# Reading tile 2's routed sums back from DRAM: the four copies issued by SyncE behind the last down weights instead of by GpSimd

## The chip, the core and the metric

The kernel runs on one core of a Trainium2 chip, in float32. The metric is the time of the program on the device in microseconds. The core has five engines with a queue each: TensorE (PE, matrix products), VectorE (DVE), ScalarE (ACT), GpSimd (POOL) and SyncE (SP, which only issues transfers). Sixteen DMA engines move the data. They are fed by the copies that SyncE issues (in the profile the queue q1, hardware_dynamic) and by those that GpSimd issues (q0, software_dynamic).

## The reference: what is computed

One inference step of a two-layer encoder on 272 prompt tokens (16 learned ones and 256 given) and 32 sample tokens, 1024 channels each:

```
layer 0: x = LN(ALPHA*x + hybrid_mixer(x));  x = LN(ALPHA*x + moe(x))
layer 1: x = LN(ALPHA*x + pool_mixer(x));    x = LN(ALPHA*x + moe(x))

moe(x):  scores = sigmoid(x @ router_w); of 8 groups of experts the best 4,
         in them the best 8 of 64 experts for each token, weights scaled to sum 2.5
         routed = sum over the 8 chosen: weight * (silu(x @ gate_e) * (x @ up_e)) @ down_e
         shared = (silu(x @ sh_gate) * (x @ sh_up)) @ sh_down
         return routed + shared
```

Each expert has gate and up weights of 1024 x 256 and down weights of 256 x 1024, 3 MB in all, 192 MB for the 64 experts of a layer. Every layer streams all of them through the on-chip memory once.

## The kernel before, in words

**Tiles.** The 304 tokens lie in `x` as three tiles of 128, 128 and 64 partitions. Tile 2 holds the last 16 prompt tokens in rows 0 to 15 and the 32 sample tokens in rows 32 to 63.

**The expert loop.** A layer has 64 experts in 32 pairs. One turn of the loop handles one pair; this text numbers them 0 to 31. Each expert gets 64 slots for the tokens routed to it (a count above 64 would bring another round; the input here needs one). A turn consists of: the gate and up products of its pair from gathered tokens (L983); the down products of the pair before it (`down_pair`, L936); a transpose of the hidden values (L886); the matrices that place the slots (L995); for three quarters of the turns the gather of later tokens (L902); and the sums of an earlier pair, in which a 0/1 matrix brings the slots back to their tokens (L930), with VectorE adding the bank to `x` (L1731). In most turns these sums cover tiles 0 and 1 only (4 banks). In the last turns of a round (`last` and `m >= QUAD`) they cover tile 2 as well (6 banks). Behind the loop stands a closing `place_add` of six banks for turn 31, whose sums VectorE adds in `add_sums(..., END_SUM_BANKS, True)`: in the order tile 0, 1, 2 of the first half of the channels, then tile 0, 1, 2 of the second.

**Tile 2 by way of DRAM.** For the other turns tile 2's part goes another way. GpSimd adds the two parts of the pair's output into `sent` (L757) and scatters its rows with an indirect copy to a table in DRAM, `tail_slots` (L760): 8 slots for each of 64 tokens, since each token has exactly 8 experts. There are 28 such sends in a round. After the last, GpSimd reads the table back into `xg_own` (L773), a buffer whose last gathered tokens are used up by then. Four copies do it: for each half of the 8 slots, one to 16 partitions (256 KB) and one to 32 partitions (512 KB), the first half of the slots on partitions 0 to 63 and the second on 64 to 127. GpSimd then adds 2048 columns, 1024 columns (L777), copies partitions 64 to 127 down to 0 to 63 (L779), adds once more (L781), waits until VectorE has finished turn 31's sums, and adds the result to tile 2 of `x` (L784). That is the fourth step on the semaphore `tail_step`. VectorE waits for all four before it begins the closing sums. Then the layer norm follows.

**The weight stream.** SyncE issues the weights in an order written out by hand (`sp_experts`). There are two slots of on-chip memory, one for even and one for odd pairs. The gate and up weights of a pair (two copies of 2 MB) are issued when the gate and up products two turns earlier are done, the down weights (one copy of 2 MB) when the down products of the pair two before have ended, which is one turn later. Every issue waits on a semaphore at SyncE and holds what is behind it. At the end of layer 0, SyncE goes on to the band matrices, the pool weights and scales (L681 to L683), waits for GpSimd's first add on `xg_own` (L684), and issues the shared weights (L632) and the first pair of layer 1 (L621).

Of the kernel before, what the change touches and what calls it, by code (L numbers as in the profile page):

```python
# [16 lines left out]
D = 1024  # L17
# [287 lines left out]
def fill(f, by_half):  # L305

    return (f % TILES, f // TILES) if by_half else divmod(f, 2)
# [49 lines left out]
def build(nc, a):  # L357
    out = a["outs"]
    ctx = ExitStack()
    with ctx:  # L360
# [5 lines left out]
        def sem(name):  # L366
            return ctx.enter_context(nc.semaphore(name))
# [195 lines left out]
        zeroed = sem("zeroed")  # L563
        slots_zeroed = sem("slots_zeroed")
# [68 lines left out]

        def sp_experts(sp, l):
# [34 lines left out]
            with sp.If(rounds - 1):  # L669
                with sp.Fori(1, rounds) as r:  # L670
                    with sp.Fori(0, TURNS) as j:
                        for u in range(2):
                            sp.wait_ge(s[f"gu_done{u}"], r * TURNS + j)
                            load_pair(sp, l, u, 2 * j + u, GU)
                            sp.wait_ge(s[f"down_done{u}"], r * TURNS + j)
                            load_pair(sp, l, u, 2 * j + u, DN)
            if l == 0:
# [6 lines left out]
                sp.wait_ge(s["tail_step"], 1)  # L684
# [57 lines left out]
        def pool_experts(gp, l):  # L742
# [27 lines left out]
            src = slots.rearrange("(k t) d -> t k d", k=TOPK)  # L770
            for h in range(2):
                for r0, n in ((0, TAIL), (SAMPLE_ROW, N_DEC)):
                    gp.dma_start(xg_own[64 * h + r0:64 * h + r0 + n, :].rearrange("p (k d) -> p k d", d=D),  # L773
                                 src[r0:r0 + n, 4 * h:4 * h + 4, :]).then_inc(s["tail_in"], 16)
            gp.wait_ge(s["tail_in"], 16 * 4)
            for i, w in enumerate((2048, 1024)):
                gp.tensor_tensor(xg_own[:, 0:w], xg_own[:, 0:w], xg_own[:, w:2 * w], ALU.add).then_inc(s["tail_step"], 1)  # L777
                gp.wait_ge(s["tail_step"], i + 1)
            gp.dma_start(xg_own[0:64, 1024:2048], xg_own[64:128, 0:1024]).then_inc(s["tail_in"], 16)  # L779
            gp.wait_ge(s["tail_in"], 16 * 5)  # L780
            gp.tensor_tensor(xg_own[0:64, 0:1024], xg_own[0:64, 0:1024], xg_own[0:64, 1024:2048], ALU.add).then_inc(s["tail_step"], 1)  # L781
            gp.wait_ge(s["tail_step"], 3)
# [933 lines left out]
        def dve_experts(dve, l, spread_weights, pick_slots):  # L1716
# [8 lines left out]
            def add_sums(base, order, by_half):  # L1725
                for f in range(len(order)):
                    t, c = fill(f, by_half)
                    rows = ROWS[t]
# [48 lines left out]
            dve.wait_ge(s["tail_step"], 4)  # L1777
            add_sums(rounds * ROUND_ADDS, END_SUM_BANKS, True)
# [421 lines left out]
```

## Time and profile before

| | |
|---|---|
| Time, median of 3 runs | 1353.18 us (1349.13 to 1353.74) |
| Time of the profiled execution | 1354.83 us |
| Its span, first to last instruction | 1353.0 us |
| TensorE busy | 1283.5 us, 95% of the span |
| VectorE busy | 570.5 us, 42% |
| ScalarE busy | 337.0 us, 25% |
| GpSimd busy | 274.8 us, 20% |
| DMA | 446.22 MB, mean 330 GB/s |
| Granted TensorE clock, mean | 0.978 of full |

How to read it: "busy" is the time in which an engine executes instructions; issuing a copy does not count, so SyncE has no row. DMA share is the mean busy share of the 16 DMA engines. The granted clock is the fraction of TensorE's full speed that the chip allowed in a stretch. The rows further down write an engine, the source line, the operation, what is written and what is read, how many instructions were merged into the row, and in square brackets how long the engine had stood idle before and what ended that idle time.

### The profile page before, as it was taken

The numbers are of one execution on the slowest core, as the hardware profiler recorded it, in microseconds if no ns is written. First come the engines' busy times: TensorE is split into PE (matmuls) and PEld (weight loads), VectorE is DVE, ScalarE is ACT, GpSimd is POOL, SyncE is SP. The second block draws the span as 40 slices with busy tenths as digits, with TensorE's granted clock in tenths as the row PEclk, the third lists the DMA queues.
The fourth block names the chain that finished last, engine by engine and source line by source line (L and its number), as shares of the span: only waits on it lengthen the run. The fifth ranks groups of instructions, "written<-read, shape, count | busy, mean of one in ns | idle before, by whom it ended". The sixth has DMA issues, their size and how long they took to land.

```text
span 1353.0 us, 17913 instructions
## 1 busy us (share of the span) xinstructions
PE 1283.5 (95%) x6318; PEld 648.7 (48%) x6318; DVE 570.5 (42%) x1231; ACT 337.0 (25%) x689; POOL 274.8 (20%) x240
## 2 busy tenths in 40 slices
PE   6999998999999999999998789999999999999985
PEld 4566546544444444444443665444444444444432
DVE  0665546434333343323352785332333333343336
ACT  0642412222222222222211341222222212222113
POOL 6130101122222221221212201122122211221120
PEclk9999898999999999999999889999999999999988
DMA  8433028599999999999999823999999999999992
GB/s 282 125 131 125 10 101 319 211 382 405 415 384 420 420 394 420 420 420 391 419 332 393 340 94 129 383 406 408 389 421 420 420 392 420 420 390 419 381 352 91
DMA packets 82516, 446.22 MB, mean 330 GB/s; under 512 B 20754, under 2 KB 22914, under 8 KB 32416
## 3 DMA queue, kind: packets, MB, share of 16 engines
q1 hardware_dynamic: 69248, 428.13, 79.2%
q0 software_dynamic: 13216, 17.39, 4.2%
q8 instruction: 33, 0.54, 0.2%
q14 instruction: 19, 0.16, 0.0%
HBM read 436.37 MB, written 35.31 MB: 349 GB/s over the span
## 4 chain that ended last, share of the span: by engine, by line
PE 89%; DMA 5%; DVE 3%; ACT 2%; issue 1%; SPq 0%; DVEq 0%
PE bank L983 32%; PE bank L902 20%; PE bank L936 15%; PE bank L930 9%; DMA sb_wslot<-in_moe_w_up_dram 4%; PE bank L886 3%; PE bank L1325 3%; PE bank L1111 1%; PE bank L1074 1%; PE bank L995 1%; DMA sb_x<-in_x_sample_dram 1%; PE bank L1102 0%; PE bank L1404 0%; ACT sb_xt L1512 0%; PE bank L1242 0%
## 5 line engine op out<-in xcount | busy, mean ns | idle before, releaser
L757 POOL TENSOR_TENSOR sb_sent<-sb_yh,sb_yl 128x1024 f32<-128x1024 f32 x56 | 134.2, 2397 | 704.1 <-DVE sb_yl L1737 579.3
L983 PE MATMUL bank<-sb_wslot,sb_xt 128*64 128x512 f32 x1024 | 230.3, 603 | 11.8 <-DMA sb_wslot<-in_moe_w_up_dram 11.8
L936 PE MATMUL bank<-sb_wslot,sb_ht 128*64 128x512 f32 x1024 | 231.0, 593 | 0.0
L983 PE MATMUL bank<-sb_wslot,sb_xg_own 128*64 128x512 f32 x1024 | 226.5, 595 | 1.7 <-ACT sb_xg_own L1456 1.7
L1731 DVE TENSOR_TENSOR sb_x<-sb_x,bank 128x512 f32<-128x512 f32 (+1 forms) x284 | 175.5, 680 | 80.4 <-PE bank L930 80.2
L1756 DVE TENSOR_TENSOR sb_hh<-sb_sg,bank 128x256 f32<-128x256 f32 x64 | 26.9, 421 | 395.7 <-ACT sb_sg L1481 395.7
L1737 DVE SCALAR_TENSOR_TENSOR sb_yl<-bank,sb_gslot,sb_yh 128x512 fp32r<-128x512 f32 x128 | 96.1, 751 | 160.6 <-ACT sb_yh L1463 160.6
L1481 ACT ACTIVATE sb_sg<-bank 128x256 f32<-128x256 f32 x64 | 24.5, 383 | 531.2 <-PE bank L983 531.2
L983 PEld LDWEIGHTS bank<-sb_wslot,sb_xt 128*64 128x64 f32 x1024 | 71.5, 139 | 154.4 <-issue 153.5
L902 PE MATMUL bank<-sb_pick,sb_xh 128*128 128x512 f32 x384 | 144.2, 405 | 0.0
L936 PEld LDWEIGHTS bank<-sb_wslot,sb_ht 128*64 128x64 f32 x1024 | 72.8, 137 | 144.6 <-issue 140.7
L983 PEld LDWEIGHTS bank<-sb_wslot,sb_xg_own 128*64 128x64 f32 x1024 | 71.4, 137 | 140.7 <-issue 139.7
L1463 ACT ACTIVATE sb_yh<-bank,sb_gslot 128x512 fp32r<-128x512 f32 x128 | 88.0, 687 | 167.0 <-PE bank L936 167.0
L930 PE MATMUL bank<-sb_yh,sb_place 128*128 128x512 f32 x284 | 115.1, 405 | 0.2
L930 PE MATMUL bank<-sb_yl,sb_place 128*128 128x512 f32 x284 | 112.4, 396 | 0.0
L902 PE MATMUL bank<-sb_pick,sb_xl 128*128 128x512 f32 x256 | 100.3, 392 | 0.0
L902 PEld LDWEIGHTS bank<-sb_pick,sb_xh 128*128 128x128 f32 x384 | 72.4, 188 | 15.4 <-issue 1.6
L760 POOL DMA_INDIRECT tail_slots<-sb_sent,sb_slot_at x56 | 56.6, 1011 | 48.5 <-POOL sb_sent L757 47.4
L930 PEld LDWEIGHTS bank<-sb_yh,sb_place 128*128 128x128 f32 x284 | 53.3, 188 | 22.8 <-DVE sb_x L1731 5.8
L930 PEld LDWEIGHTS bank<-sb_yl,sb_place 128*128 128x128 f32 x284 | 53.3, 188 | 11.3
L1456 ACT ACTIVATE sb_xg_own<-bank 128x512 f32<-128x512 f32 x64 | 38.4, 599 | 71.1 <-PE bank L902 71.1
L902 PEld LDWEIGHTS bank<-sb_pick,sb_xl 128*128 128x128 f32 x256 | 48.3, 189 | 8.4
(327 smaller groups left out, 1156.6 us busy)
## 6 DMA issues: line engine op xcount, KB each, us to landing
sb_wslot<-in_moe_w_gate_dram SPq DMA_DIRECT2D x64, 2048.0 KB, 10.5
sb_wslot<-in_moe_w_up_dram SPq DMA_DIRECT2D x64, 2048.0 KB, 15.5
sb_wslot<-in_moe_w_down_dram SPq DMA_DIRECT2D x64, 2048.0 KB, 17.5
sb_w_in_hi<-in_w_in_dram SPq DMA_DIRECT2D x2, 2048.0 KB, 14.0
tail_slots<-sb_sq POOLq DMA_DIRECT2D x16, 256.0 KB, 4.5
sb_w_in_lo<-in_w_out_dram SPq DMA_DIRECT2D x1, 4096.0 KB, 13.9
sb_w_in_lo<-in_w_in_dram SPq DMA_DIRECT2D x2, 1024.0 KB, 11.6
sb_ln_g<-in_ln_g_dram POOLq DMA_DIRECT2D x4, 512.0 KB, 5.3
```

The lines of the kernel that those rows point to most:

```text
L757: gp.tensor_tensor(sent[:, :], yh[:, :].bitcast(F32), yl[:, :].bitcast(F32), ALU.add).then_inc(s["sent_made"], 1)
L760: gp.indirect_dma_start(out=slots, out_offset=bass.IndirectOffsetOnAxis(ap=slot_at[1 - u][:, 0:1], axis=0), in_=sent[:, :], in_offset=None ...
L886: return pe.transpose(dst, src, ident[0:n, 0:n])
L902: last = pe.matmul(dst, lhs, rhs, start=i == 0, stop=i == len(pairs) - 1)
L930: last = pe.matmul(banks.tile[order[f]][:, :], place[u][:, t * P:(t + 1) * P], part[:, c * 512:(c + 1) * 512], start=h == 0, stop=h == 1)
L936: last = pe.matmul(y_b[c][64 * e:64 * e + 64, :], ht[:, k, 64 * e:64 * e + 64], w_down[slot(l, u)][:, e, k * D + c * 512:k * D + (c + 1) * ...
L983: last = pe.matmul(gu_b[64 * e:64 * e + 64, :], xgt[b][:, k, sl], w_gu[slot(l, u)][:, :, e, k * FE:(k + 1) * FE], start=k == 0, stop=k == ...
L1325: last = pe.matmul(mo[t, c][second(t, c), :], ot, w_out[:, k, c * 512:(c + 1) * 512], start=k == 4, stop=k == 3)
L1456: act.activation(xgt[b][:, kk, :], banks.tile[2 + c][:, :], ACT.Copy).then_inc(s[f"xg_copied{c}"], 1)
L1463: act.activation(yh[:, c * 512:(c + 1) * 512], banks.tile[4 + c][:, :], ACT.Copy, scale=gslot[:, u, :]).then_inc(s[f"yh_ready{c}"], 1)
L1731: dve.tensor_tensor(dst, dst, banks.tile[order[f]][0:rows, :], ALU.add).then_inc(s["added"], 1)
L1737: dve.scalar_tensor_tensor(out=yl[:, cc], in0=banks.tile[4 + c][:, :], scalar=gslot[:, u, :], in1=yh[:, cc].bitcast(F32), op0=ALU.mult, op ...
```

## The change

The four read-back copies leave GpSimd's program and become a function `load_tail` in SyncE's. SyncE calls it in both layers after the down weights of the last pair (and after any further rounds), having waited until `tail_step` is 1. GpSimd raises `tail_step` to 1 by itself after the last send and then waits for the copies as before. All later counts of `tail_step` move up by one. GpSimd's copy between partitions gets a semaphore of its own, `tail_moved`, counted over both layers. In layer 0 SyncE's former wait on `tail_step` in front of the shared weights goes, as the wait in `load_tail` lies ahead of it. VectorE's wait for the add into tile 2 moves from in front of all six closing sums to in front of the third, the first one that touches tile 2.

```diff
@@ in build @@
+        tail_moved = sem("tail_moved")
@@ new function @@
+        def load_tail(sp, l):
+
+            s = L[l]
+            src = a["tail_slots"][l].rearrange("(k t) d -> t k d", k=TOPK)
+            sp.wait_ge(s["tail_step"], 1)
+            for h in range(2):
+                for r0, n in ((0, TAIL), (SAMPLE_ROW, N_DEC)):
+                    sp.dma_start(xg_own[64 * h + r0:64 * h + r0 + n, :].rearrange("p (k d) -> p k d", d=D),
+                                 src[r0:r0 + n, 4 * h:4 * h + 4, :]).then_inc(s["tail_in"], 16)
@@ sp_experts @@
+            load_tail(sp, l)
             if l == 0:
                 uses = rounds * TURNS
                 sp.wait_ge(s["gu_done0"], uses)
...
-                sp.wait_ge(s["tail_step"], 1)
                 sp.wait_ge(s["down_done0"], uses)
                 load_shared(sp, 1)
@@ pool_experts @@
-            src = slots.rearrange("(k t) d -> t k d", k=TOPK)
-            for h in range(2):
-                for r0, n in ((0, TAIL), (SAMPLE_ROW, N_DEC)):
-                    gp.dma_start(xg_own[64 * h + r0:64 * h + r0 + n, :].rearrange("p (k d) -> p k d", d=D),
-                                 src[r0:r0 + n, 4 * h:4 * h + 4, :]).then_inc(s["tail_in"], 16)
+            gp.sem_inc(s["tail_step"], 1)
             gp.wait_ge(s["tail_in"], 16 * 4)
             for i, w in enumerate((2048, 1024)):
                 gp.tensor_tensor(xg_own[:, 0:w], xg_own[:, 0:w], xg_own[:, w:2 * w], ALU.add).then_inc(s["tail_step"], 1)
-                gp.wait_ge(s["tail_step"], i + 1)
-            gp.dma_start(xg_own[0:64, 1024:2048], xg_own[64:128, 0:1024]).then_inc(s["tail_in"], 16)
-            gp.wait_ge(s["tail_in"], 16 * 5)
+                gp.wait_ge(s["tail_step"], i + 2)
+            gp.dma_start(xg_own[0:64, 1024:2048], xg_own[64:128, 0:1024]).then_inc(tail_moved, 16)
+            gp.wait_ge(tail_moved, 16 * l + 16)
...
-            gp.wait_ge(s["tail_step"], 3)
+            gp.wait_ge(s["tail_step"], 4)
@@ dve_experts @@
-            def add_sums(base, order, by_half):
+            def add_sums(base, order, by_half, tail=None):
                 for f in range(len(order)):
                     t, c = fill(f, by_half)
+                    if tail is not None and (t, c) == (2, 0):
+                        dve.wait_ge(tail, 5)
...
-            dve.wait_ge(s["tail_step"], 4)
-            add_sums(rounds * ROUND_ADDS, END_SUM_BANKS, True)
+            add_sums(rounds * ROUND_ADDS, END_SUM_BANKS, True, s["tail_step"])
```

## Rows read from the trace of the kernel before

**Rows 1.** Profile page, section 4: the chain that ended last, by engine

```profile
PE 89%; DMA 5%; DVE 3%; ACT 2%; issue 1%; SPq 0%; DVEq 0%
```

**Rows 2.** Who waited for whom, PE, 660 to 760 us: total us, times, longest

```profile
PE bank L983 <- DMA sb_wslot<-in_moe_w_up_dram: 5.9, 2, 5.5
```

**Rows 3.** Timeline, layer 1, PE, turns 30 and 31: start us, us, what, idle before

```profile
1299.55 9.28 PE L983 MATMUL bank<-sb_wslot,sb_xt 128*64 128x512 f32 x32 [5.89 <-DMA sb_wslot<-in_moe_w_up_dram]
...
1316.42 7.09 PE L983 MATMUL bank<-sb_wslot,sb_xt 128*64 128x512 f32 x32
```

**Rows 4.** Stretches: us, busy us (instructions) by engine, then PEclk, DMA share, GB/s

```profile
1255.00:1270.00 15.00, 15.00 (x71) 7.08 (x69) 7.14 (x15) 3.61 (x7) 3.38 (x2) 1.00 1.02 420
...
1285.00:1300.00 15.00, 9.11 (x41) 4.07 (x39) 6.13 (x13) 2.41 (x5) 1.61 (x1) 0.91 1.02 288
1300.00:1310.00 10.00, 10.00 (x40) 3.08 (x38) 0.42 (x1) 0.38 (x1) 5.79 (x3) 0.80 1.01 415
```

**Rows 5.** Timeline, layer 1, POOL and DVE at the layer's end

```profile
1273.41 2.17 POOL L773 DMA_DIRECT2D sb_xg_own<-tail_slots  x4 [8.28 <-issue]
1298.39 6.91 POOL L777 TENSOR_TENSOR sb_xg_own<-sb_xg_own 128x2048 f32<-128x2048 f32 x2 [22.81 <-DMA sb_xg_own<-tail_slots]
...
1313.49 2.38 POOL L781 TENSOR_TENSOR sb_xg_own<-sb_xg_own 64x1024 f32<-64x1024 f32 x1 [7.33 <-DMA sb_xg_own<-sb_xg_own]
1332.84 2.36 POOL L784 TENSOR_TENSOR sb_x<-sb_x,sb_xg_own 64x1024 f32<-64x1024 f32 x1 [16.97 <-DVE sb_x L1731]
...
1336.18 3.66 DVE L1731 TENSOR_TENSOR sb_x<-sb_x,bank 128x512 f32<-128x512 f32 x6
```

**Rows 6.** DMA, 1273 to 1300 us (rates in 40 slices), and the read-back's landings

```profile
GB/s 425 413 425 401 461 401 376 225 158 237 218 194 328 255 291 291 297 249 249 267 243 255 212 255 127 225 237 285 249 279 291 291 291 291 297 346 394 413 449 400
DMA packets 1291, 8.09 MB, mean 300 GB/s; under 512 B 112, under 2 KB 112, under 8 KB 496
...
q0 software_dynamic: 448, 1.57, 22.3%
...
sb_xg_own<-tail_slots POOLq DMA_DIRECT2D x2, 512.0 KB, 19.1
sb_xg_own<-tail_slots POOLq DMA_DIRECT2D x2, 256.0 KB, 13.5
...
DMA to landing us min/median/max: 8.5/16.8/23.3
```

**Rows 7.** Down weights of turns 28, 30, 31, layer 1: issues (us), landings after issue

```profile
1259.48 0.37 SPq L621 DMA_DIRECT2D sb_wslot<-in_moe_w_down_dram  x1
...
sb_wslot<-in_moe_w_down_dram SPq DMA_DIRECT2D x1, 2048.0 KB, 19.0
...
1289.47 23.20 SPq L621 DMA_DIRECT2D sb_wslot<-in_moe_w_down_dram  x2
...
sb_wslot<-in_moe_w_down_dram SPq DMA_DIRECT2D x1, 2048.0 KB, 31.4
...
sb_wslot<-in_moe_w_down_dram SPq DMA_DIRECT2D x1, 2048.0 KB, 13.5
```

**Rows 8.** Layer 0: D28's issue and landing, turn 30, POOL's third add, closing sums, next products

```profile
674.55 0.37 SPq L621 DMA_DIRECT2D sb_wslot<-in_moe_w_down_dram  x1
...
sb_wslot<-in_moe_w_down_dram SPq DMA_DIRECT2D x1, 2048.0 KB, 18.7
...
714.17 8.43 PE L983 MATMUL bank<-sb_wslot,sb_xt 128*64 128x512 f32 x32 [5.45 <-DMA sb_wslot<-in_moe_w_up_dram]
...
728.01 2.38 POOL L781 TENSOR_TENSOR sb_xg_own<-sb_xg_own 64x1024 f32<-64x1024 f32 x1 [7.01 <-DMA sb_xg_own<-sb_xg_own]
...
750.49 3.66 DVE L1731 TENSOR_TENSOR sb_x<-sb_x,bank 128x512 f32<-128x512 f32 x6
...
758.84 8.39 PE L902 MATMUL bank<-sb_wslot,sb_x 128*128 128x128 f32 x48 [6.55 <-DVE sb_x L1823]
```

**Rows 9.** Line 760, the indirect sends of both layers: time to landing

```profile
DMA to landing us min/median/max: 2.9/8.0/8.7
```

## The prediction, before the result

> **What bounds the kernel now.** I read the chain of waits first: the matmul engine holds 89% of the chain that ends last, DMA 5% [rows 1]. So a transfer costs time only where the matmul engine waits for it, or where the closing chain of a layer does. The list of who waited for whom, over the last turns of layer 0, has one such place: the expert products waited for up weights, 5.5 us at once [rows 2]. In the timeline of layer 1 this is turn 30: it stood idle for 5.89 us, and then its own products took 9.28 us where those of turn 31 took 7.09 [rows 3]. The stretches tell why they were slow: the granted clock was 0.91 in the stretch of the wait and 0.80 in the one after it, against 1.00 before (of the two levels, 1.2 and 2.4 GHz, the engine ran partly at the lower one once it had stood idle) [rows 4]. Layer 0 has the same pair, 5.45 us idle and 8.43 us of products [rows 8].
>
> Why turn 30 waits is in the DMA rows. Before the read-back the 16 DMA engines move 420 GB/s; from 1285 to 1300 us they are as busy (share 1.02) and move 288 [rows 4]. GpSimd had issued the four read-back copies from 1273.41 [rows 5]. From 1273 to 1300 us 8.09 MB moved [rows 6], of which the read-back is 2 x (256 + 512) KB = 1.57 MB. The other 6.52 MB are 15.5 us at 420 GB/s, so **the read-back took 27 - 15.5 = 11.5 us of the DMA engines**, three times the 3.7 us that 1.57 MB need at that rate.
>
> Last, the closing chain of the layer on GpSimd: two adds, a copy between partitions, an add, and the add into x, which waited 16.97 us for VectorE [rows 5]. GpSimd now has 17 us in hand.
>
> **Step 1, the weights' queue.** SyncE's copies land in the order of issue. Call turn n's down weights Dn. D28 landed at 1259.48 + 19.0 = 1278.5 in layer 1 [rows 7] and at 674.55 + 18.7 = 693.3 in layer 0 [rows 8]. Undisturbed copies of 2 MB follow each other by 4.9 us: D30 at 1289.47 + 31.4 = 1320.9, D31, the second issue of the merged row, at 1312.3 + 13.5 = 1325.8 [rows 7]; by 420 GB/s it is 5.0, and I take 4.95. Without the read-back seven copies follow D28 at that pace: gate 30, up 30, D29, gate 31, up 31, D30, D31. Up 30 then lands at 1288.4, while turn 30 wants it at 1299.55 - 5.89 = 1293.7. The wait and the slow products go: 5.89 + (9.28 - 7.09) = **8.1 us** in layer 1. In layer 0 they are 5.45 + (8.43 - 7.09) = **6.8 us**. Nothing new covers this: it is the whole gain, 14.9 us, if nothing else is late.
>
> **Step 2, what is late next.** The read-back now stands behind D31 in SyncE's queue. D31 is issued some 8.1 us earlier than its 1312.3, at 1304.2, and lands at 1278.5 + 7 x 4.95 = **1313.1** (727.9 in layer 0). The read-back's four issues follow at once. Each costs SyncE what the issue in [rows 7] shows, 0.37 us, with the gaps some 1.8 us for four, while D31 is still under way, and nobody waits for SyncE there: free. Its new wait, for GpSimd's mark that the last send is over, is free too, as that was so before 1273.41. Behind the waiting SyncE stand only the reads for layer 1 (step 3). From D31's landing all is serial:
> - the read-back by itself, R;
> - 7.4 us to the issue of the partition copy: 0.2 to start, 6.91 for two adds, 0.30 [rows 5];
> - the partition copy, C, from issue to the next add: 0.57 + 7.33 = 7.9 us in layer 1 [rows 5] and about 7.6 in layer 0 (0.57 + 7.01, [rows 8]), beside weights both times. In layer 0 the queue is full in the changed kernel too (band, pool and shared weights, then layer 1's first pair): C = 7.6. In layer 1 nothing else moves by then; GpSimd's copies land from 2.9 us upwards [rows 9], and I take 3.5 between 2.9 and 7.9;
> - 2.4 us for its add and 2.5 us for the add into x [rows 5].
>
> That is 12.3 + C + R, and only then can VectorE start its third closing sum, the first of tile 2: at 727.9 + 12.3 + 7.6 + R = 747.8 + R in layer 0, at 1313.1 + 12.3 + 3.5 + R = 1328.9 + R in layer 1. Before, the third sum started two sums of 0.61 us behind the first, at 750.49 + 1.2 = 751.7 [rows 8] and 1336.18 + 1.2 = 1337.4 [rows 5]. Against before this is R - 3.9 and R - 8.5, **2R - 12.4 us in all**. It holds while VectorE really waits there; without the wait it would be at the third sum at 744.9 and 1329.3, so from R = 0.4 on. That it waits at its third sum and no longer at its first is counted in this: the two sums before lie beside the wait.
>
> **R, the cost that no row shows.** From below: 1.57 MB at 420 GB/s, 3.7 us. The share of its own queue gives 6.0 us (22.3% of 27 us), the time taken from the weights 11.5 us. From above: the four landings, 8.5 us after issue for the first and 23.3 for the last, issued 0.5 us apart, medians 13.5 and 19.1 for the two sizes [rows 6]; worked back, they lie at 1281.9, 1288.8, 1293.0 and 1298.2. From 1277.7, the slice where the rate fell from 376 to 225 GB/s, that is 20.5 us with weights between; alone it can't well be more. The nearest row is that of the 11.5, the same copies on the same engines. I take **10.5**, a little less, since engines that have only this to move may overlap some of it. A sign against the low end: the slowness came with the copies' shape, as the same engines were at 420 GB/s until they began.
>
> Here the Trainium skill bears on it: "SBUF — State Buffer", section on the DMA port swizzle, says that a copy's bandwidth hangs on how many of 16 ports its partitions reach, four neighbours to a port and +32 on the same one. By it the copies to 16 partitions reach 4 ports and those to 32 reach 8, each with 64 KB through every port it uses; at its 435 GB/s for 16 ports this is an estimate of 2.4 us each, 9.6 us in a row, and the sum would be +6.8 us. So it speaks against the change. The trace agrees in kind: between landings the second 256 KB took 4.1 us and the 512 KB 6.9 and 5.3, less than twice.
>
> **Step 3, what else moves.** In layer 0 the band and pool copies go out earlier, and queue behind the read-back: 2.6 MB, 6.2 us, landed by 727.9 + 10.5 + 6.2 = 744.6; the matmul engine came to them at 758.84, after VectorE's norm [rows 8], and later now. The shared weights and layer 1's first pair follow, 9.7 MB until about 768, before layer 1's experts. Nothing there. The longer idle of the matmul engine between the layers could cost clock in its first products: 0 to 1 us, taken as 0.
>
> **Sum.** 2 x 10.5 - 12.4 = +8.6 us (layer 0 +6.6, layer 1 +2.0). The profiled execution took 1354.83 us (span 1353.0): 1363.4 in its terms. It stands 1.65 us above the median of 1353.18, so I predict 1361.8.
>
> **The rivals.** (a) *The read-back is fast*, as alone on the hardware queue it moves like the weights. R = 3.7 gives -5.0 us, 1348.2; it decides from R = 6.2 down. For it: turn 30's wait surely goes, and the queue's own share says 6.0. Against: the 11.5. If the partition copy of layer 0 finds room as well (C = 3.5), it is -9.1, 1344.1. (b) *Moderate*: R from 6.2 to 9.6, 0 to +6.8 us; at 7.5, 1355.8. (c) *As slow alone as between weights*: R from 13; at 14, +15.6, 1368.8. The landings allow it, the engines' rate speaks against it. (d) *The change doesn't remove the wait*: the weights of turn 30 are late anyway. Then D31 lands as before, at 1325.8 and not 1313.1, so all behind it is 12.7 us later in each layer than forecast: 1387. Against it: D28 landed 19.0 us after its issue, D30, behind the read-back, 31.4 [rows 7]. (e) *All hidden*: -14.9 us, 1338.3; it needs a read-back that takes no time.
>
> **Chances.** Forecast (R 9.6 to 13) 0.48, (b) 0.28, (a) 0.14, (c) 0.07, (d) 0.02, (e) 0.01. Half a per cent, 6.8 us, is about what a measurement of this kernel can tell from no change. Slower by more is R above 9.6, the forecast with (c) and (d): 0.57. Faster by more needs (a) with room for the partition copy, or (e): 0.07. Within: 0.36. The range leaves out the ends of (a) and (c): 1350 (R = 4.6) to 1368 (R = 13.6).
>
> **What would show it.** In the changed profile: no DMA wait of turn 30 and its products at 7.1 us (step 1); turn 31 at about 724 and 1308.3; GpSimd's first add near 738.6 and 1323.8, which reads off R; VectorE waiting for GpSimd between its second and third closing sum, 13 and 10 us (step 2). I am wrong if the add into x starts before 749 and 1335: then R was small, and the kernel is not slower; and wrong in step 1 if turn 30 still waits.

## The result, and the profile after

The changed kernel takes **1364.21 us** (median of 4 runs, 1362.29 to 1365.73) where the kernel before takes 1353.46 on the same chip (4 runs, 1349.13 to 1355.46). The ratio is 1.0079, with a 95% interval of 1.0054 to 1.0104: slower, by 10.75 us between the medians. The forecast was 1361.8 with a range of 1350 to 1368, and slower by over 0.5% was given 0.57. The profiled execution took 1365.73 us (span 1363.7, granted clock 0.973; before 1354.83, 1353.0 and 0.978).

I compare the two traces by segments that begin where turn 29's first products start and end where the closing norm of the layer starts (line 1823's first instruction). Ahead of that the kernels do almost the same work, and yet their profiled executions begin turn 29 of layer 0 anywhere from 686.3 to 694.0 us, in no order that a kernel explains; the segments are free of that. Times of landing are read from rows that round to 0.1 us.

| kernel, one execution | layer 0, us | layer 1, us | turn 29 to 30, 30 to 31 (layer 1) |
|---|---|---|---|
| before | 60.21 | 60.97 | 20.64, 16.87 |
| after | 68.52 | 65.70 | 14.68, 14.67 |
| difference | +8.3 | +4.7 | -8.2 in all |

The span grew by 10.7 us: 13.0 in the two segments and 1.1 between them, less 3.45 ahead of turn 29 of layer 0. The 1.1 is no more than this stretch, from layer 0's norm to layer 1's turn 29, varies over all kernels here, 524.6 to 526.0 us.

First the chain that ended last, by engine, in the changed kernel. Against [rows 1] GpSimd (POOL) has come into it with 2%, DMA has one per cent less, VectorE one more: a wait for GpSimd took the place of one for a transfer.

```profile
PE 88%; DMA 4%; DVE 4%; POOL 2%; ACT 1%; issue 1%; SPq 0%; POOLq 0%; DVEq 0%
```

The changed kernel's PE timeline in layer 1, products of turns 29, 30 and 31 (start, us, what, instructions). It answers to [rows 3]:

```profile
1284.91 7.09 PE L990 MATMUL bank<-sb_wslot,sb_xt 128*64 128x512 f32 x32
...
1299.59 7.09 PE L990 MATMUL bank<-sb_wslot,sb_xt 128*64 128x512 f32 x32
...
1314.26 7.09 PE L990 MATMUL bank<-sb_wslot,sb_xt 128*64 128x512 f32 x32
```

No row has an idle time behind it, all three take 7.09 us, and they are 14.67 apart. The wait of 5.89 us and the products of 9.28 us are gone. The same three rows stand in layer 0 at 690.52, 705.19 and 719.86.

The changed kernel's stretches in layer 1 (us, busy us and instructions by engine, granted clock, DMA share, GB/s), which answer to [rows 4]:

```profile
1290.00:1313.00 23.00, 23.00 (x104) 9.37 (x100) 9.34 (x22) 4.82 (x10) 0.00 (x0) 1.00 1.01 411
1318.00:1324.00 6.00, 6.00 (x30) 2.01 (x28) 0.51 (x2) 1.07 (x2) 0.00 (x0) 1.00 1.03 104
1324.00:1333.00 9.00, 8.98 (x39) 3.93 (x36) 6.37 (x13) 2.40 (x5) 0.11 (x1) 1.00 0.69 89
```

Turns 29 and 30 now run at a clock of 1.00, all at 2.4 GHz. The slow DMA has not gone away, it has moved: from 1318 to 1324 the engines are busy (share 1.03) at 104 GB/s, and then 89. Together that is 0.62 + 0.80 = 1.4 MB in 15 us.

SyncE's issues in layer 1, the changed kernel: down weights of turns 30 and 31 (first row), the four read-back copies (second). Where [rows 7] has 23.20 us for the pair, there are 15.04.

```profile
1295.48 15.04 SPq L622 DMA_DIRECT2D sb_wslot<-in_moe_w_down_dram  x2
1311.42 1.88 SPq L642 DMA_DIRECT2D sb_xg_own<-tail_slots  x4
```

Their landings, each from a DMA view of one stretch of the changed kernel (us from issue to landing). In order: D30, D31, the last read-back copy, the copy between partitions.

```profile
sb_wslot<-in_moe_w_down_dram SPq DMA_DIRECT2D x1, 2048.0 KB, 18.5
...
sb_wslot<-in_moe_w_down_dram SPq DMA_DIRECT2D x1, 2048.0 KB, 13.6
...
sb_xg_own<-tail_slots SPq DMA_DIRECT2D x1, 512.0 KB, 20.0
...
sb_xg_own<-sb_xg_own POOLq DMA_DIRECT2D x1, 256.0 KB, 2.9
```

D30 was issued at 1295.48 and landed at 1314.0. D31, issued at 1310.15, landed at 1323.8; the last read-back copy, issued at 1312.85, at 1332.8, **18.8 us after D30**. In layer 0 the three are at 719.6, 727.3 and 736.6, 17.0 us from first to last.

Then GpSimd in layer 1 of the changed kernel, against [rows 5]:

```profile
1332.89 6.99 POOL L784 TENSOR_TENSOR sb_xg_own<-sb_xg_own 128x2048 f32<-128x2048 f32 x2 [61.49 <-DMA sb_xg_own<-tail_slots]
1340.19 0.58 POOL L786 DMA_DIRECT2D sb_xg_own<-sb_xg_own  x1 [0.31 <-POOL sb_xg_own L784]
1343.15 2.33 POOL L788 TENSOR_TENSOR sb_xg_own<-sb_xg_own 64x1024 f32<-64x1024 f32 x1 [2.38 <-DMA sb_xg_own<-sb_xg_own]
1345.65 2.33 POOL L791 TENSOR_TENSOR sb_x<-sb_x,sb_xg_own 64x1024 f32<-64x1024 f32 x1 [0.17 <-POOL sb_xg_own L788]
```

and VectorE beside it, two closing sums, the wait, and the other four sums (the first of them tile 2's, whose 64x512 stands for the merged row) with the norm behind them:

```profile
1334.02 1.28 DVE L1740 TENSOR_TENSOR sb_x<-sb_x,bank 128x512 f32<-128x512 f32 x2
1348.10 2.47 DVE L1740 TENSOR_TENSOR sb_x<-sb_x,bank 64x512 f32<-64x512 f32 x4 [12.81 <-POOL sb_x L791]
1350.61 1.42 DVE L1823 BATCH_NORM_STATS2 sb_ln_st<-sb_x 128x6 f32<-128x512 f32 x2
```

This is the new wait: GpSimd used to wait 16.97 us for VectorE here, now VectorE waits 12.81 us for GpSimd. In layer 0 it is 15.6, as the list of who waited for whom has it for the changed kernel's DVE, 735 to 775 us (total, times, longest):

```profile
DVE sb_x L1740 <- POOL sb_x L791: 15.6, 1, 15.6
```

### The profile page after: what moved, and what is told of

Its sections match the earlier page's. It is cut to its first block, busy times and chain, and to the rows that moved or that the text cites. A ratio compares the mean times of both kernels' runs of the same rounds, so it can differ in the third digit from the quotient of the medians.

```text
span 1363.7 us, 17914 instructions
## 1 busy us (share of the span) xinstructions
PE 1276.8 (94%) x6318; PEld 646.5 (47%) x6318; DVE 570.6 (42%) x1231; ACT 337.0 (25%) x689; POOL 270.6 (20%) x232
## 4 chain that ended last, share of the span: by engine, by line
PE 88%; DMA 4%; DVE 4%; POOL 2%; ACT 1%; issue 1%; SPq 0%; POOLq 0%; DVEq 0%
PE bank L990 32%; PE bank L909 19%; PE bank L943 15%; PE bank L937 8%; PE bank L893 3%; DMA sb_xg_own<-tail_slots 3%; PE bank L1332 3%; PE bank L1081 1%; PE bank L1118 1%; PE bank L1002 1%; POOL sb_xg_own L784 1%; DMA sb_xg_own<-sb_xg_own 1%; DMA sb_x<-in_x_sample_dram 1%; PE bank L1411 0%; PE bank L1109 0%
## 5 line engine op out<-in xcount | busy, mean ns | idle before, releaser
L990 PE MATMUL bank<-sb_wslot,sb_xt 128*64 128x512 f32 x1024 | 226.8, 595 | 0.0
L909 PEld LDWEIGHTS bank<-sb_pick,sb_xh 128*128 128x128 f32 x384 | 72.4, 188 | 15.3 <-issue 1.6
## 6 DMA issues: line engine op xcount, KB each, us to landing
sb_wslot<-in_moe_w_gate_dram SPq DMA_DIRECT2D x64, 2048.0 KB, 10.5
sb_wslot<-in_moe_w_up_dram SPq DMA_DIRECT2D x64, 2048.0 KB, 15.5
```

Of the source, the lines that this page charges most:

```text
L909: last = pe.matmul(dst, lhs, rhs, start=i == 0, stop=i == len(pairs) - 1)
L990: last = pe.matmul(gu_b[64 * e:64 * e + 64, :], xgt[b][:, k, sl], w_gu[slot(l, u)][:, :, e, k * FE:(k + 1) * FE], start=k == 0, stop=k == ...
```

## The experiments

Each ran beside the kernel before; ratios are against that, with 95% intervals. "Copies" are the four of the read-back, two to 16 partitions (256 KB each) and two to 32 (512 KB each).

**1. No read-back at all.** What is the whole of the read-back worth?

```diff
-            for h in range(2):
-                for r0, n in ((0, TAIL), (SAMPLE_ROW, N_DEC)):
-                    gp.dma_start(xg_own[64 * h + r0: ...], src[ ... ]).then_inc(s["tail_in"], 16)
-            gp.wait_ge(s["tail_in"], 16 * 4)
...
-            gp.wait_ge(s["tail_in"], 16 * 5)
+            gp.wait_ge(s["tail_in"], 16)
```

> The kernel before without its four read-back copies; GpSimd adds what the buffer happens to hold. It leaves out the read-back of tile 2's sums. Theory (the read-back alone makes turn 30 wait): both waits of 5.5 and 5.9 us go, the products of turn 30 take 7.1 us, and the kernel is 14 to 16 us faster than before, 1338. Rival (the weights of turn 30 are late anyway): a wait of 3 us or more stays in turn 30, and the gain is under 6 us.

Measured: 1333.56 us, ratio 0.9855 (0.9834 to 0.9876). Its segments are 52.84 and 52.81 us, 7.4 and 8.2 below those of before, 15.5 in all. PE's timeline in layer 1 of this kernel has turns 30 and 31 as

```profile
1280.66 7.09 PE L977 MATMUL bank<-sb_wslot,sb_xt 128*64 128x512 f32 x32
...
1295.33 7.09 PE L977 MATMUL bank<-sb_wslot,sb_xt 128*64 128x512 f32 x32
```

So the wait of turn 30 and the slow products behind it are the read-back's work, and all that it costs in the two segments is 15.5 us (14.9 in the prediction). The medians differ by 19.0; 3.5 us of that lie outside the segments and I have no cause for them.

**2. Half of the read-back, behind D31.** The changed kernel with two of the four copies; half the rows that it adds up are then not read.

```diff
-            for h in range(2):
+            for h in range(1):
...
-            gp.wait_ge(s["tail_in"], 16 * 4)
+            gp.wait_ge(s["tail_in"], 16 * 2)
```

> The changed kernel with only the first two of its four read-back copies (slots 0 to 3 of each token, 256 and 512 KB, to partitions 0 to 15 and 32 to 63). It leaves out slots 4 to 7. In the changed kernel, from D30's landing to the read-back's last landing it was 17.0 us in layer 0 and 18.8 in layer 1, so 12.0 and 13.8 beyond D31's own 5. Theory (the read-back is moved at a slow rate all through): this falls to 6 and 7, and the kernel is 12 to 13 us faster than the changed one, 1352. Rival (it is a delay at the start or the end of the read-back, whatever its size): it stays within 2 us of 12 and 13.8, and the kernel at 1362 to 1364.

Measured: 1352.79 us, ratio 0.9994 (0.9978 to 1.0011), segments 63.12 and 60.14. From D30's landing to the last copy's it took 11.7 us in layer 0 and 13.2 in layer 1; less the 5.0 of D31 that is 6.7 and 8.2, where four copies took 12.0 and 13.8. Without half of the bytes a little less than half of R is off the path (5.3 and 5.6 us), and the segments fall by as much, 5.4 and 5.6 us. The kernel is level with the one before. The prediction's own form, 2R - 12.4, gives +2.5 us for these two R, and the segments are 2.1 above before: the loss hangs on the duration of the read-back, as its formula has it.

**3 and 4. The same rows to more partitions.** With the DRAM rows ordered by token, then slot (two constants of the table), neighbouring partitions read neighbouring rows. Experiment 3 has two copies, to 32 and 64 partitions, still 1.57 MB. Experiment 4 has one copy to all 128, 2.10 MB, gaps included. Both need the copy between partitions at 512 KB where it was 256.

```diff
-    put(cst, CST, "slot_base", p - TAIL_ROWS - NOWHERE)
+    put(cst, CST, "slot_base", TOPK * p - 1 - NOWHERE)
...
-                ts(tmp[:, 2, :], chosen[:, 2, :], float(TAIL_ROWS), None, ALU.mult)
+                ts(tmp[:, 2, :], chosen[:, 2, :], 1.0, None, ALU.mult)
... experiment 3
+            for r0, n in ((0, TAIL), (SAMPLE_ROW, N_DEC)):
+                sp.dma_start(xg_own[2 * r0:2 * r0 + 2 * n, :], src[2 * r0:2 * r0 + 2 * n, :]) ...
... experiment 4
+            sp.dma_start(xg_own[:, :], a["tail_slots"][l].rearrange("(p r) d -> p (r d)", p=P)) ...
... both
-            gp.dma_start(xg_own[0:64, 1024:2048], xg_own[64:128, 0:1024]) ...
+            gp.dma_start(xg_own[0:64, 1024:3072], xg_own[:, 0:1024]) ...
```

> The changed kernel with the DRAM table in the order token, slot, so that a partition reads 16 KB in one piece: half a token's slots on each of two neighbouring partitions. Two copies, 512 KB to partitions 0 to 31 and 1 MB to partitions 64 to 127, the same 1.57 MB. GpSimd's copy between partitions then brings 512 KB in place of 256. Theory P (the time hangs on the partitions that a copy reaches, a quarter or a half of the ports): each copy reaches half, so 2.4 + 4.8 = 7 us beyond D31, about 5 to 6 us less per layer than the changed kernel, less 1 us for the larger partition copy: 1354 to 1356. Rival Q (it is the pieces of 4 KB, or DRAM rows far apart): 16 KB pieces in one stretch run at the full 420 GB/s, 3.7 us beyond D31, 1347 to 1349. Rival S (it is SyncE's queue behind weights, whatever the shape): 12 us stay, 1363 to 1366.

> As the kernel with two copies (table in the order token, slot; SyncE behind D31), but one copy of the whole table, 2.1 MB, to all 128 partitions. More bytes, all ports. Theory P: 5.0 us beyond D31, less than the two copies take for 1.57 MB, and 2 us per layer faster than those: 1350 to 1352. Rival Q (the time hangs on bytes and pieces): 1.3 us per layer slower than the two copies. Rival S: no better than the changed kernel, 1364 or more.

Experiment 3: 1361.33 us, ratio 1.006 (1.0037 to 1.0083), segments 70.46 and 64.17. Experiment 4: 1357.64 us, ratio 1.0042 (1.0023 to 1.0061), segments 66.09 and 60.66. SyncE's issues and the landings of D30 and of the last copy in layer 1, experiment 3:

```profile
1299.18 15.04 SPq L622 DMA_DIRECT2D sb_wslot<-in_moe_w_down_dram  x2
1315.13 0.87 SPq L641 DMA_DIRECT2D sb_xg_own<-tail_slots  x2
...
sb_wslot<-in_moe_w_down_dram SPq DMA_DIRECT2D x1, 2048.0 KB, 18.5
...
sb_xg_own<-tail_slots SPq DMA_DIRECT2D x1, 1024.0 KB, 15.8
```

Experiment 4, the same, with D31's landing in between, and its copy between partitions:

```profile
1291.49 15.04 SPq L622 DMA_DIRECT2D sb_wslot<-in_moe_w_down_dram  x2
1307.44 0.34 SPq L639 DMA_DIRECT2D sb_xg_own<-tail_slots  x1
...
sb_wslot<-in_moe_w_down_dram SPq DMA_DIRECT2D x1, 2048.0 KB, 18.7
...
sb_wslot<-in_moe_w_down_dram SPq DMA_DIRECT2D x1, 2048.0 KB, 9.0
...
sb_xg_own<-tail_slots SPq DMA_DIRECT2D x1, 2048.0 KB, 12.6
...
sb_xg_own<-sb_xg_own POOLq DMA_DIRECT2D x1, 512.0 KB, 6.5
```

In experiment 4 D30 lands at 1291.49 + 18.7 = 1310.2 and the copy at 1307.44 + 12.6 = 1320.0: 9.8 us, of which D31 has 5.0 (issued at 1306.16, it landed at 1315.2). So **2.10 MB to 128 partitions took 4.9 us, and 1.57 MB to 16 and 32 took 12.0 and 13.8**. Experiment 3 lies between, 9.6 and 8.6 us beyond D31's 5.0 for the same 1.57 MB. So bytes don't set the time, the copies' shape does. The transfers in the traces say the same one by one. A weight transfer of 8 KB takes 0.31 us. The read-back's 16 KB pieces took 0.61 us each in experiment 4 and 1.24 in experiment 3, and the 4 KB pieces of the changed kernel 0.42 (layer 0) and 0.54 (medians). Experiments 3 and 4 have pieces of one size, so between them the size is not the cause; against the four copies it changed too. (The forms also differ both in the partitions that a copy reaches and in the number of copies; these runs don't part the two.) Both kernels missed the times that I had expected. In experiment 3 R itself was 2.6 and 1.6 us above the 7 of theory P. The larger part, and in experiment 4 the whole, is a term that I had priced at 1 us a layer: the doubled copy between partitions took 12.3 us in layer 0 and 6.5 in layer 1 where the single one took 7.6 and 2.9, and it stands on the same chain. R alone fell by 7.1 and 8.9 us, the doubled copy gave back 4.7 and 3.6 of that, and the segments fell by 2.4 and 5.0.

**5. The wide copy from GpSimd, as before.** Experiment 4's read-back and copy between partitions in the kernel before, at the old place.

> The kernel before with the table in the order token, slot, and one read-back copy of 2.1 MB to all 128 partitions, issued by GpSimd where the four were; GpSimd's partition copy brings 512 KB. Theory P with step 1 of the prediction: the copy takes 5 us from the weights in place of 11.5, up 30 lands at 1293.4 against 1293.7, so turn 30 waits 0 to 2 us, its products run at 7.1 to 8 us, and everything behind stays hidden: 11 to 15 us faster than before, 1339 to 1343. Rival (the queue of GpSimd costs the weights as much whatever the shape): a wait of 5 us or more in turn 30, and the time of before, 1353.

Measured: 1350.06 us (12 runs), ratio 0.9975 (0.9953 to 0.9997), segments 59.68 and 60.48. Who waited for whom on PE in layer 1 of this kernel, and the landing of the copy between partitions:

```profile
PE bank L979 <- DMA sb_wslot<-in_moe_w_up_dram: 4.6, 1, 4.6
```

```profile
sb_xg_own<-sb_xg_own POOLq DMA_DIRECT2D x1, 512.0 KB, 12.3
```

and PE's timeline there, turn 31:

```profile
1306.09 10.06 PE L979 MATMUL bank<-sb_wslot,sb_xt 128*64 128x512 f32 x32 [4.63 <-DMA sb_wslot<-in_moe_w_up_dram]
```

The stretch in which the wide copy moved beside the weights has the whole rate, where [rows 4] has 288:

```profile
1266.20:1279.60 13.40, 13.31 (x61) 5.44 (x59) 5.81 (x13) 2.40 (x5) 0.54 (x1) 1.00 1.01 421
```

Turn 30's wait is gone with GpSimd still issuing. But the expected 1339 to 1343 was missed by 7 us or more, as not everything behind stayed hidden: a wait of 4.6 us has appeared one turn later (4.4 in layer 0). The transfer ahead of it that neither the kernel before nor experiment 1 has is the 512 KB copy between partitions, issued at 1287.17 and under way for 12.3 us; experiment 9 takes it away.

**6. The read-back ahead of D31 instead of behind it.**

```diff
                         for u in range(2):
...
+                if u:
+                    load_tail(sp, l)
                 load_pair(sp, l, u, ..., DN)
...
-            load_tail(sp, l)
```

> The changed kernel with its four read-back copies one place earlier in SyncE's queue, ahead of D31 instead of behind it. Theory (the kernel is slower because the read-back stands last in the weight queue, with nothing left to hide it): the read-back lands some 5 us earlier in each layer, the partition copy of layer 1 may find D31 beside it (up to +4 us), and D31, now 12 us later, is there at about 1325 against the 1323 at which it is wanted (0 to 3 us). In all 2 to 9 us faster than the changed kernel, 1355 to 1362. Rival (the place in the queue doesn't matter): 1364.

Measured: 1356.02 us, ratio 1.0029 (1.0011 to 1.0046), segments 64.49 and 61.52. In layer 1 the last copy landed at 1327.8 and D31 behind it at 1332.5; D30, ahead of them, was at 1318.2. PE's waits in layer 1 of this kernel:

```profile
PE bank L944 <- DMA sb_wslot<-in_moe_w_down_dram: 4.5, 1, 4.5
```

The closing chain starts earlier, a turn waits in its place (2.6 us in layer 0), and 4.0 and 4.2 us a layer of the changed kernel's loss come back. The kernel is still slower than the one before: the place in the queue chooses who waits for the narrow copies.

**7. Two queues at once.** SyncE issues two of the four copies behind D31, GpSimd the other two at the same time, held back until D30 is in.

```diff
-            for h in range(2):                      # SyncE
+            for h in range(1):
...
+            gp.wait_ge(s["down_in0"], 16 * TURNS)
+            for h in (1,):
+                ... gp.dma_start(xg_own[64 * h + r0: ...], src[ ... ]).then_inc(tail_moved, 16)
```

> The changed kernel, with the second half of the slots (partitions 64 to 79 and 96 to 127) read by GpSimd, once D30 has landed, and the first half (partitions 0 to 15 and 32 to 63) by SyncE behind D31 as before. Theory P: the two halves reach different ports, so side by side they take little more than one, and beside D31 the second is partly hidden: the last landing comes 4 to 7 us earlier in each layer, 1351 to 1357. Rival (the engines' time for these pieces counts, not the ports): the same work in other order, within 2 us of 1364.

Measured: 1359.37 us, ratio 1.0057 (1.0037 to 1.0076), segments 65.99 and 62.49. From D30's landing to the last copy's it took 14.9 and 15.1 us, against 17.0 and 18.8 from one queue. The time fell between the two theories: the copies gain 2.1 and 3.7 us by going side by side, not half. So most of their cost isn't that they stand in one queue behind each other. What the rest is, this run doesn't tell.

**8. VectorE's wait back at its first closing sum.**

```diff
-            add_sums(rounds * ROUND_ADDS, END_SUM_BANKS, True, s["tail_step"])
+            dve.wait_ge(s["tail_step"], 5)
+            add_sums(rounds * ROUND_ADDS, END_SUM_BANKS, True)
```

> The changed kernel with VectorE's wait for tile 2 put back in front of all six closing sums. Theory: two sums of 0.61 us come behind the wait in each layer, and the kernel is 2.4 us slower than the changed one, 1366.6. Rival: VectorE's place of waiting is free (the sums overlap anyway), 1364.

Measured: 1362.31 us (1359.47 to 1366.06), ratio 1.0083 (1.0062 to 1.0104), segments 69.14 and 66.17, 0.6 and 0.5 us above those of the changed kernel. The medians can't tell the two apart. VectorE's closing sums in layer 1, all six behind the wait:

```profile
1347.13 3.67 DVE L1740 TENSOR_TENSOR sb_x<-sb_x,bank 128x512 f32<-128x512 f32 x6 [13.28 <-POOL sb_x L791]
```

The segments alone show only half of it, as in this execution the last read-back copy landed 0.4 us (layer 0) and 0.6 us (layer 1) sooner after D30 than in the changed kernel. From that landing to the norm it took 23.6 and 19.0 us, against 22.5 and 17.8 in the changed kernel. So the later place of the wait is worth 1.1 and 1.2 us a layer, as the theory has it: two sums, and too little to have masked anything of the result.

**9 and 10. The wide copy without the copy between partitions.** With the rows in the new order, what the copy between partitions and the last two adds do is the sum of partitions 2p and 2p+1. A matrix product does that: one more product for each of the two closing sums of tile 2 in a layer, into the same bank, with a 128 x 64 matrix of zeros and ones. GpSimd loads this matrix in each layer (32 KB), the products of these two sums are cut to 64 rows, and VectorE has no wait for tile 2 any more. The order of the rows and the wide copy are those of experiment 4.

```diff
+            gp.dma_start(fold, a["fold"]) ...
...
+                    if folds:
+                        pe.wait_ge(*tail)
+                        last = pe.matmul(banks.tile[order[f]][0:TAIL_ROWS, :], fold, xg_own[:, c * 512:(c + 1) * 512],
+                                         start=False, stop=True)
...
-            gp.dma_start(xg_own[0:64, 1024:2048], xg_own[64:128, 0:1024]) ...
-            gp.tensor_tensor(xg_own[0:64, 0:1024], ... ALU.add) ...
-            gp.tensor_tensor(x[0:64, 2, :], x[0:64, 2, :], xg_own[0:64, 0:1024], ALU.add) ...
...
-            dve.wait_ge(s["tail_step"], 4)                 # experiment 9
```

In experiment 9 GpSimd issues the read-back at its old place, in experiment 10 SyncE does behind D31.

> The kernel before, GpSimd in its old place, with one read-back copy of 2.1 MB to 128 partitions, and TensorE in place of GpSimd's partition copy and last two adds: in the closing sums one more product per half of tile 2, with a 0/1 matrix that adds the partitions 2t and 2t+1, goes into the same bank. The runs so far: from the start of turn 29 to the closing norm a layer takes 60.2 and 61.0 us before, 52.8 without read-back; with the wide copy alone turn 30's wait was gone but turn 31 waited 4.4 and 4.6 us behind the 512 KB partition copy, 59.7 and 60.5. Theory (both copies that reach only part of the partitions are what makes the weights late): with neither of them both waits go, 53.5 us in each layer, 14 to 16 us faster than before, 1337. Rival (any 2.1 MB taken from the weights costs a wait): 3 us or more of waiting stay in each layer, 1343 or more.

> The changed kernel, SyncE behind the last down weights, with the same wide copy and the same product in place of GpSimd's partition copy and last adds. With the wide copy the read-back landed 39 us after turn 29's start; two adds of 7 us bring it to 46.3, and the closing sum of tile 2 is wanted at about 50. Theory (the place costs only what the chain behind it is too long): all is hidden, 53.5 us in each layer, within 2 us of the same kernel with GpSimd in its old place, 1337 to 1339. Rival (the place behind D31 costs in itself): 57 us or more in each layer, 1345 or more.

Measured: 1339.29 us, ratio 0.9906 (0.9887 to 0.9924), and **1337.79 us, ratio 0.9899 (0.988 to 0.992)**, both faster than either kernel of the case. Their segments are the same, 53.71 and 53.73 us for 9, 53.72 twice for 10: 0.9 above those with no read-back at all, where the two added products of a layer (four instructions in the trace) are 2.1 us of PE time. PE waits for no DMA in them. The timeline of the end of layer 1 in experiment 10, GpSimd, VectorE and the added products:

```profile
1304.53 7.04 POOL L784 TENSOR_TENSOR sb_xg_own<-sb_xg_own 128x2048 f32<-128x2048 f32 x2 [44.47 <-DMA sb_xg_own<-tail_slots]
...
1314.33 3.23 DVE L1740 TENSOR_TENSOR sb_x<-sb_x,bank 128x512 f32<-128x512 f32 x5
1314.49 1.07 PE L937 MATMUL bank<-sb_xg_own,sb_pos_x 128*64 128x512 f32 x2
...
1318.21 0.68 DVE L1740 TENSOR_TENSOR sb_x<-sb_x,bank 64x512 f32<-64x512 f32 x1 [0.65 <-PE bank L937]
1318.92 1.42 DVE L1823 BATCH_NORM_STATS2 sb_ln_st<-sb_x 128x6 f32<-128x512 f32 x2
```

GpSimd is done at 1311.6, 2.9 us before the first added product needs it. The wait for GpSimd is gone, and so is turn 31's wait of experiment 5. Since 9 and 10 have equal segments, who issues the read-back, and where, doesn't matter once it is wide and the chain behind it short. Wide alone is not enough: with the long chain the two places differ by 6.4 us in layer 0 (experiments 4 and 5).

**11 and 12. The added products with the four narrow copies.** The other half of that cross: the old order of the rows, the matrix adds partitions p and p + 64, issued by SyncE behind D31 (11) or by GpSimd (12).

> The changed kernel with its four narrow copies, and only GpSimd's partition copy and last two adds replaced by the product in the closing sums. The last copy landed 46.0 and 47.9 us after turn 29's start, so the adds end at 53.2 and 55.1 and the norm comes at about 56.5 and 58.4 in place of 68.5 and 65.7: 18 to 20 us faster than the changed kernel, 6 faster than before, 1346. Rival (GpSimd's chain isn't what the closing sums wait for): 1360 or more.

> The kernel before with its four narrow copies in their old place, and only GpSimd's partition copy and last two adds replaced by the product in the closing sums. Theory (before, that chain was hidden, and turn 30's wait comes from the four copies alone): turn 30 still waits 5.5 to 5.9 us, 60 to 61.5 us in each layer, within 3 us of before. Rival (a shorter chain is worth something by itself): faster than before by 5 us or more.

Measured: experiment 11 1349.74 us, ratio 0.9985 (0.9968 to 1.0002), segments 59.12 and 59.23; experiment 12 1354.53 us, ratio 1.0006 (0.9989 to 1.0023), segments 62.38 and 62.24. PE's waits in layer 1 of experiment 11, with its first added product (two instructions):

```profile
PE bank L937 <- POOL sb_xg_own L784: 3.9, 1, 3.9
```

```profile
1328.83 1.74 PE L937 MATMUL bank<-sb_xg_own,sb_cst 128*64 128x512 f32 x2 [3.88 <-POOL sb_xg_own L784]
```

and PE's waits in layer 1 of experiment 12:

```profile
PE bank L983 <- DMA sb_wslot<-in_moe_w_up_dram: 5.5, 1, 5.5
```

Experiment 11 fell short of its forecast (1346, segments 56.5 and 58.4). The copies landed no later than assumed, 46.0 and 46.2 us after turn 29's start, but from the first added product on it took 6 us to the norm, where I had allowed 3.3 from the end of the adds: tile 2 is the third of six sums, and the products behind the wait ran slower (1.74 us where 1.07 is the time without it). In experiment 12 turn 30 waits 5.8 and 5.5 us, but its products took 9.9 and 10.0 us against 8.4 and 9.3 before, so the segments are 2.2 and 1.3 us above before.

| read-back | GpSimd issues, old place | SyncE issues, behind D31 |
|---|---|---|
| four narrow copies, adds as before | 60.2, 61.0 (before) | 68.5, 65.7 (after) |
| one wide copy, 512 KB between partitions | 59.7, 60.5 | 66.1, 60.7 |
| four narrow copies, added products | 62.4, 62.2 | 59.1, 59.2 |
| one wide copy, added products | 53.7, 53.7 | 53.7, 53.7 |

(Segments of layers 0 and 1, us.) With the narrow copies and the short chain each place has its own wait, 5.5 to 5.8 us for up weights or 3.8 to 3.9 for GpSimd. There, moving the issue gains 3 us a layer once the chain behind it is short, and loses 5 to 8 when it is long.

## Why the prediction was right, and where it was off

**Step 1 held.** No DMA wait in turns 30 and 31, products of 7.09 us, turns 14.67 us apart. The gain was 8.2 us in layer 1 (8.1 predicted) and 7.4 in layer 0 (6.8). Layer 0's term was short because I had priced turn 30's wait alone, and [rows 2] counts two waits, 5.9 us in all: turn 31 had waited for some 0.5 us too. That doesn't enter the sum, which was made from landings. Experiment 1 shows that the read-back, and nothing else in the queue, was the cause. **Rival (d) is out.**

**Step 2 held in its mechanism: the closing chain of GpSimd is what is late next. Its term R was sized too small, and "from D31's landing all is serial" was not so.** To set the times beside the predicted ones I shift them by turn 29's start, 3.45 us later in layer 0 and 6.00 earlier in layer 1.

| | layer 0, predicted | measured | layer 1, predicted | measured |
|---|---|---|---|---|
| D30 has landed | 722.9 | 723.0 | 1308.2 | 1308.0 |
| D31 has landed | 727.9 | 730.8 | 1313.1 | 1317.8 |
| last read-back copy | 738.4 | 740.0 | 1323.6 | 1326.8 |
| third closing sum | 758.3 | 760.0 | 1339.4 | 1342.1 |
| against before | +6.6 | +8.3 | +2.0 | +4.7 |

- *R.* Taken as 10.5 us behind D31's own 5.0; measured 12.0 in layer 0 and 13.8 in layer 1, 4.8 us more over both. That is the miss of the segments, +13.0 where +8.6 was predicted, and 0.4 us that the terms around it gave back. I had taken a little less than the 11.5 of [rows 6], on the thought that engines with only this to move may overlap some of it. They took more, not less. The transfers in the trace of the kernel before show what the 11.5 was made of in layer 1. The copies' own 384 pieces of 4 KB took 6.0 us of the 16 engines' time, 0.25 us each. The 687 weight pieces of 8 KB in the same time took 0.45 us each, against 0.31 beside the wide copy of experiment 5: 687 x 0.14 / 16 = 6.0 us more. So the row priced a mixture, half of it slower weights. Behind D31 the same 384 pieces took 9.6 us of the engines' time in layer 0 and 12.7 in layer 1. R also varies between executions: in experiments 8 and 11, with the same copies in the same place, it was 11.6 and 12.1 in layer 0, 13.3 and 11.7 in layer 1. Layer 1 was inside rival (c), R from 13, in the profiled execution; experiment 11 puts it back in the forecast's range.
- *D31 itself came late*, which the chain did not have. It landed 7.8 and 9.8 us after D30, not 5.0; from its landing to the last copy's it then took only 9.2 and 9.0 us, less than the 10.5. The read-back's copies had been issued by then and share its last stretch. In experiment 4, with one wide copy behind it, D31 landed 5.0 us after D30 in both layers, so it is the narrow copies that delay it. So two errors met, a late start and a shorter rest, and the first was the larger. In the table this is inside R, as both end at the last copy.
- *The 12.3 us and C.* From the last landing to the third closing sum it took 20.0 us in layer 0 (19.9 predicted) and 15.3 in layer 1 (15.8). The copy between partitions took 7.6 beside the weights, as predicted, and 2.9 with nothing else moving, where I took 3.5.
- *VectorE's wait* was 15.6 and 12.8 us (13 and 10 predicted): R's miss again.

**Step 3 held** as far as runs tell: PE waited for none of the weights behind the read-back in layer 0. It stood idle for 22.3 us at the layer's end where it was 6.55 [rows 8], and its first 48 products then took 7.72 us against 8.39 before, so taking the clock's price there as 0 was right. The 1.1 us between the segments are in other kernels as well.

"SBUF — State Buffer", section on the DMA port swizzle, in the Trainium skill lets a copy's bandwidth hang on the ports that its partitions reach. Experiments 3 and 4 agree in kind and the one with 128 partitions in size: by it the estimate for 2 MB to 16 ports is 4.8 us, and 4.9 was measured. By landings the two narrow forms took longer than its estimates: 9.6 us for four copies against 12.0 and 13.8, 7.2 for two against 9.6 and 8.6. By the engines' time for the copies' own pieces it is nearer: 9.6 and 12.7 us for four, 7.5 and 7.3 for two. For R the row was the nearer price.

**The medians** differ by 10.75 us where the segments differ by 13.0. The forecast of 1361.8 came within 2.4 us, and part of that is luck: the steps, with what the segments measured put in, would set the changed kernel 13 us above before. In the profiled pair the rest is the 3.45 us by which turn 29 of layer 0 began sooner, less the 1.1 between the segments. Why executions differ by some us ahead of that turn stays open.

Rivals (a), (b) and (e) fell with R. A fast read-back would have come true with another shape: one wide copy has R = 4.9. Even then the kernel was slower (experiment 4, by 0.4%), with the doubled copy between partitions on the same chain.

## What to carry to other kernels

When a transfer in the middle of a stream holds up its neighbours, ask first for how long it holds the DMA engines, and why that is more than its bytes at the stream's rate; here that was three times as long, and giving the copy another shape, with the copy between partitions replaced by products, gained 13.7 us in the segments where moving it lost 13.0. A transfer that is moved to the end of a queue stands at the head of a serial chain: add up that chain and compare it with the slack that it uses up (17 us here), before counting what the stream gains. What the transfer took from others (11.5 us) was less here than what it took as a link of that chain (11.6 to 13.8 over three executions): with no reason shown for less, such a row is not rounded down.

## What the runs showed that I had not expected

- **A narrow copy slows the copy ahead of it in its own queue.** The down weights of turn 31, 2 MB, landed 5.0 us after those of turn 30 with a wide copy behind them, 6.8 and 7.5 us with two copies to 32 and 64 partitions, and 7.8 and 9.8 with four to 16 and 32. With only two of those four (experiment 2) it was 7.2 and 9.9, so halving their number does not bring it back.
- **Busy DMA engines at a quarter of the rate.** 104 GB/s at a share of 1.03 (1318 to 1324 us, changed kernel) against 411 at 1.01 just before. Each piece was under way for longer: 4 KB took 0.54 us there, 8 KB of the weights 0.31. The share of busy time of the DMA engines doesn't tell what they move; read both.
- **Copies between partitions are dear beside a stream.** 256 KB took 2.9 us alone and 7.6 beside weights, 512 KB 6.5 and 12.3. In experiment 5 a turn of the experts waited 4.6 us for the weights behind it.
- **A short stall costs again in the products behind it.** Turn 31 of experiment 5 stood idle for 4.63 us, and its 32 products took 10.06 us; at a granted clock of 1.00 (2.4 GHz, the changed kernel's stretch above) they take 7.09. The stretch of this turn has a granted clock of 0.69:

```profile
1306.00:1316.00 10.00, 9.91 (x34) 2.97 (x36) 0.00 (x0) 0.00 (x0) 0.00 (x0) 0.69 0.80 331
```

The first added product of experiment 11 (two instructions) took 1.74 us after 3.88 us of idle, 1.07 in experiment 10 without it.
